# First superstep of a two-layer expert kernel: all expert_u rows in two ticks, more expert_v rows, and earlier

**Profile.** The page is one execution under the profiler, slowest core; times in us unless marked ns, Lnnn a source line. Parts: engine busy times, 40 slices in busy tenths (PEclk is TensorE's granted clock), DMA queues, the critical chain, the costliest instruction groups (busy, mean ns, idle before and its releaser), DMA issues.

```text
span 3460.6 us, 23572 instructions
## 1 busy us (share of the span) xinstructions
PE 2353.6 (68%) x7198; PEld 782.6 (23%) x7198; DVE 2173.9 (63%) x5644; ACT 268.9 (8%) x515; POOL 2152.5 (62%) x2184
## 2 busy tenths in 40 slices
PE   7223886567875874688978276667798845766598
PEld 6111222121212221122212121212232212111122
DVE  3898287776666777635467776963626877745500
ACT  3000100100000000001100000000010000000000
POOL 0456566656676665667566656666756765667665
PEclk9656898688987987799999688778899977987799
DMA  6589798999899999997898989999789989999998
GB/s 239 222 312 345 269 367 336 347 353 377 328 380 357 361 377 411 409 410 288 309 370 317 378 328 384 366 360 372 286 304 357 348 345 352 368 385 392 369 378 329
DMA packets 331593, 1201.35 MB, mean 347 GB/s; under 512 B 40898, under 2 KB 41290, under 8 KB 329418
## 3 DMA queue, kind: packets, MB, share of 16 engines
q0 software_dynamic: 313344, 1140.99, 86.9%
q1 hardware_dynamic: 17034, 49.94, 3.8%
q10 hardware_dynamic: 1088, 8.91, 0.6%
HBM read 1188.82 MB, written 10.87 MB: 347 GB/s over the span
## 4 chain that ended last, share of the span: by engine, by line
POOL 32%; DVE 18%; issue 15%; another core or an unknown queue 15%; PE 13%; DMA 5%; ACT 1%; ACTq 0%; DVEq 0%; POOLq 0%
POOL rows L591 32%; DVE rows L1436 8%; PE acc L990 6%; DMA rows<-in_expert_v,idsT 3%; DVE work L1165 2%; PE psB L933 2%; PE psA L805 1%; DMA rows<-in_expert_u,ids 1%; DVE work L1251 1%; DMA w_in_sb<-in_w_in 1%; DVE work L1244 1%; DVE work L1241 1%; DVE work L1285 0%; DVE work L1291 0%
## 5 line engine op out<-in xcount | busy, mean ns | idle before, releaser
L990 PE MATMUL acc<-rows,strip 128*32 128x512 f32 x4352 | 1566.5, 652 | 570.0 <-DMA rows<-in_expert_v,idsT 392.3
L1436 DVE CUSTOM_DVE_ANT_0 rows<-rows,psH 128x1024 f32<-128x1024 f32 x1088 | 1290.7, 1219 | 354.5 <-DMA rows<-in_expert_u,ids 246.2
L591 POOL DMA_INDIRECT rows<-in_expert_v,idsT x1088 | 1116.7, 1026 | 630.6 <-issue 284.6
L591 POOL DMA_INDIRECT rows<-in_expert_u,ids x1088 | 1034.7, 951 | 662.2 <-issue 316.1
L990 PEld LDWEIGHTS acc<-rows,strip 128*32 128x32 f32 x4352 | 352.5, 115 | 1673.8 <-issue 1084.5
L1165 DVE SCALAR_TENSOR_TENSOR work<-zbuf,chan,work 128x128 f32<-128x128 f32 (+1 forms) x870 | 217.2, 325 | 21.3 <-DVE work L1165 15.7
L805 PE MATMUL psA<-w_out_sb,hT 128*128 128x512 f32 x320 | 161.1, 646 | 25.4 <-ACTq L668 25.4
L1443 DVE TENSOR_TENSOR x_out<-acc,x_out 128x1024 f32<-128x1024 f32 (+1 forms) x10 | 12.2, 1220 | 260.2 <-PE acc L990 177.9
L933 PE MATMUL psB<-w_q_sb,hT 128*128 128x512 f32 x288 | 143.5, 649 | 33.1 <-issue 17.0
L841 PE MATMUL psB<-w_in_sb,hT 128*128 128x512 f32 x288 | 137.8, 628 | 27.1 <-DVE hT L1147 27.1
L858 PE MATMUL psA<-w_in_sb,hT 128*128 128x512 f32 x288 | 138.0, 629 | 0.0
(11 more groups left out here) (184 smaller groups left out, 1351.6 us busy)
## 6 DMA issues: line engine op xcount, KB each, us to landing
rows<-in_expert_u,ids POOLq DMA_INDIRECT x1088
rows<-in_expert_v,idsT POOLq DMA_INDIRECT x1088
w_in_sb<-in_w_in ACTq DMA_DIRECT2D x4, 2176.0 KB, 23.8
w_in_sb<-in_w_in SPq DMA_DIRECT2D x4, 2176.0 KB, 28.0
w_out_sb<-in_w_out SPq DMA_DIRECT2D x2, 4096.0 KB
w_q_sb<-in_w_q SPq DMA_DIRECT2D x2, 4096.0 KB
x_out<-x_mid SPq DMA_DIRECT2D x10, 512.0 KB
x_mid<-x_mix SPq DMA_DIRECT2D x8, 512.0 KB
```

The lines of the kernel that those rows point to most:

```text
L591: nc.gpsimd.indirect_dma_start(out=rows[:, j, :], out_offset=None, in_=table[:, :], in_offset=bass.IndirectOffsetOnAxis(ap=index, axis=0))\
L990: last = nc.tensor.matmul(acc[LS * a:LS * (a + 1), half:half + 512], strip[:, first:first + LS], rows[:, at % RING, half:half + 512], star ...
L1436: nc.vector.tensor_tensor_reduce(rows[:, j, :], rows[:, j, :], psH[:, :], 1.0, 0.0, ALU.mult, ALU.add, dots[:, r:r + 1]).then_inc(s_free[j ...
```

**Timings so far.**

| | us | share of the span |
|---|---|---|
| median of 3 runs | 3460.44 (3457.12 to 3462.47) | |
| profiled execution, time | 3462.72 | |
| its span | 3460.6 | |
| TensorE matmul busy | 2353.6 | 68% |
| VectorE busy | 2173.9 | 63% |
| GpSimd busy | 2152.5 | 62% |
| ScalarE busy | 268.9 | 8% |
| DMA queue of the row fetches, of 16 engines' span | | 86.9% |

**Computes.**

```
def mixer(h, ...):
    p = h @ w_in                       # u_pool, c_val, c_gate, s_h, s_b, s_c
    z = c_val * sigmoid(c_gate)
    zc = causal_depthwise(z, w_dw)     # width 31
    y_b = silu(layer_norm(zc + b_dw, ln_g, ln_b))
    out = concat([y_a, y_b, y_c]) @ w_out

def peer(h, w_q, sub_keys, expert_u, expert_v):
    q = (t @ w_q).reshape(T, 8, 2, 64)
    s = einsum('thpd,hpnd->thpn', q, sub_keys)
    ...                                # top 16 of each half, top 16 of their sums: ids, gates
    act = gelu(einsum('td,thkd->thk', xb, expert_u[ids]))
    return einsum('thk,thkd->td', gates * act, expert_v[ids])
```

**Modification.** All 104 u rows of item 0 that superstep 0 takes now belong to ticks 1 and 2, where they belonged to ticks 1 to 7. VectorE therefore takes them before it sets `hT` of the second tile in tick 3. The dot products of item 0 end in tick 3, so GELU is in tick 3 (it was 8), the product with the gates in 4 (8), and the turn of the coefficients in 5 (9). Superstep 0 fetches v rows 0 to 111 from tick 6 on, where it fetched 0 to 95 from tick 10 on. Superstep 1 fetches the other 16 in its ticks 0 to 24, where it fetched 32.

```diff
+U_FIRST = [0, 1, 1] + [0] * 39
 U_WEIGHT = [0, 5, 5, 6, 7, 7, 7, 7, 1, 1, 1, 1, 2] + [5] * 11 + [7, 7, 0, 0] + [0] * 14
...
-V_FIRST = [0] * 8 + [11, 17, 12, 12, 8, 5, 5, 3, 3, 3, 8, 3, 3, 3, 3, 3, 11, 11, 4] + [9] * 12 + [0, 0, 1]
+V_FIRST = [0] * 6 + [8, 8, 11, 14, 12, 12, 8, 5, 5, 3, 3, 3, 8, 3, 3, 3, 3, 3, 11, 11, 4] + [9] * 12 + [0, 0, 1]
...
-U_END = [8, 26, 26, 26, 8, 26, 26, 8, 26, 26]
+U_END = [3, 26, 26, 26, 8, 26, 26, 8, 26, 26]
...
-AT_ONCE = {GELU: 0, WEIGH: 0, TURN: 1}
-
-V_PLAN = {0: [(10, 42, 0, 0, 96)], 1: [(0, 25, 0, 96, 128), (29, 42, 1, 0, 56)],
+
+V_PLAN = {0: [(6, 42, 0, 0, 112)], 1: [(0, 25, 0, 112, 128), (29, 42, 1, 0, 56)],
...
     def u_at(n, tick):
-        return [("u", n, r) for r in share(U_WEIGHT, 0, U_END[n], 0, picks(n), tick)] if 0 <= n < ITEMS else []
+        return [("u", n, r) for r in share(U_WEIGHT if n else U_FIRST, 0, U_END[n], 0, picks(n), tick)] if 0 <= n < ITEMS else []
 
 
     def taken_at(n, tick):
         if n:
             return u_at(n, tick)
-        return [("u", 0, r) for r in share(U_WEIGHT, 0, U_END[0], TAKEN, KPICK, tick)]
+        return [("u", 0, r) for r in share(U_FIRST, 0, U_END[0], TAKEN, KPICK, tick)]
...
     def ended(n, tick, ago):
-        return [n] if n < ITEMS and tick == U_END[n] + (ago if n else AT_ONCE[ago]) else []
+        return [n] if n < ITEMS and tick == U_END[n] + ago else []
```

**Outcome.** Slower: a run takes 0.9% more time than it did.

| | before | after |
|---|---|---|
| median of 10 runs | 3460.04 us (3448.77 to 3464.62) | 3488.63 us (3477.78 to 3504.69) |
| ratio to before, 95% interval | | 1.009 (1.0069 to 1.0111) |
| span of the profiled execution | 3460.6 us | 3489.5 us |
| superstep 0, superstep 1 | 311.4, 318.4 us | 353.4, 302.7 us |

The kernel became 0.9% slower, 24 to 38 us. The forecast was 6 us faster.

What follows compares the result with a forecast made beforehand. The prediction took row fetches to set the pace where the change acts: +16 us in superstep 0 and -22 us in superstep 1 sum to -6 us, later supersteps unchanged. Forecast 3454 us, range 3438 to 3472.

Steps and rivals of the forecast that it cites:

- +16 us for superstep 0: Superstep 0, up to the second tile's mean: late first projection moves the mean to 374 us, 16 us later.
- Moving the u rows into ticks 1 and 2 cannot end them sooner: Superstep 0's u rows: fetches at 1.38 us each set the pace, last issued near 309 us in both kernels.
- The chain from the last u row over the projection and the convolution: Second tile: gated product done at 340 us, then 32 us and 2 us of pooling and history: mean at 374 us.
- The 29 v rows ahead of the mean: TensorE before the second tile's mean: about 29 v rows instead of 11, so the ring isn't full during the convolution.
- The convolution followed almost undisturbed: Kernel before, second tile: GELU at 326 us, mean's matmuls at 357.8 us, some 32 us later.
- The rest of superstep 0 behind the mean keeps its length: Superstep 0 after the mean: some 83 rows left against 85, so its length stays.
- Superstep 1 loses 16 rows: Superstep 1, held by fetches: 16 rows fewer at 1.38 to 1.52 us each save 22 to 24 us.
- The strongest way to the other side: Late projection costs 20 us, superstep 1 gives back half its 22 us: 3469 us; slower by over 0.2%: chance 0.30.

**Why the prediction was wrong.**

The main cause of the 0.9% (median 3460.0 to 3488.6 us) is that the change moved the second tile's first projection out from under the u fetches into a time in which nothing can be fetched. The last u row is used at 324.1 us before and at 321.3 us after. Behind it the ring of 13 buffers fills with v rows, and GpSimd stops until TensorE uses one, which stands behind the projection in TensorE's order. The convolution follows, and its taps (one multiply-add each) hold the issues of GpSimd. From the last u row to the last tap it took 34 us before, with the DMA engines idle for 19 us of it, and 54 us after, with 40 us idle. With the projection put back under the u rows, the early v rows starting one tick later, and the 112 v rows kept, the ratio fell from 1.009 to 1.0018.

The second part of the cause is the hold by the taps. With the projection left late and the convolution's running sums in PSUM, so that the taps held no issue, the ratio was 1.0024. Each remedy alone takes back most of the loss, so the two costs can't be added up: both act on the idle time of the same stretch. With both remedies the ratio was 0.9992 (0.9976 to 1.0008). That isn't the kernel before restored, as the kernel before pays for a hold of 13.95 us itself.

The idle time of the DMA engines in this stretch (its length times one minus the DMA share) goes with the time of the kernel in all eight kernels:

| kernel | idle, us | ratio to the kernel before |
|---|---|---|
| projection put back, sums in PSUM | 15 | 0.9992 |
| before | 19 | 1 |
| before, with only 16 v rows moved | 20 | 1.0019 |
| changed, projection put back | 25 | 1.0018 |
| changed, sums in PSUM | 27 | 1.0024 |
| changed | 40 | 1.0090 |
| changed, 112 v rows from tick 10 on | 43 | 1.0077 |
| changed, v rows as before | 44 | 1.0071 |

It doesn't order the last three among themselves, nor the three at 20 to 27 us; there the intervals of the ratios overlap. The rows behind the table that are not shown above are these, of the kernels with only the 16 v rows moved, with the changed kernel's sums in PSUM, with v rows from tick 10 on, and with v rows as before:

```profile
327.00:360.90 33.90, 12.63 (x64) 5.05 (x65) 28.42 (x104) 3.01 (x9) 23.58 (x9) 0.60 0.40 145
...
322.50:375.00 52.50, 46.64 (x184) 19.89 (x185) 30.26 (x108) 4.88 (x10) 16.03 (x18) 0.91 0.48 172
...
323.20:375.50 52.30, 40.48 (x152) 19.23 (x153) 30.86 (x112) 5.90 (x12) 14.03 (x6) 0.89 0.18 71
...
323.80:377.90 54.10, 40.39 (x147) 19.07 (x148) 30.68 (x110) 5.89 (x12) 14.06 (x6) 0.88 0.18 70
```

The step of the forecast that failed is its +16 us for superstep 0, where 42 us were measured. It priced superstep 0 by the work of the engines up to the second tile's mean, and not by the fetches that don't go out meanwhile. So it let TensorE take 29 v rows ahead of the mean, where it had taken 11, at no cost, and put the mean at 374 us. The mean started at 399.4 us. Fewer rows ahead of it don't mend this: with the u rows moved and the v rows as before, 11 rows stood ahead and the mean started at 377.4 us, but then the rest of superstep 0 took 146.6 us in place of 133.0, and superstep 0 was still 31 us longer than before. The missing 26 us are most of the 35 us between forecast and result; superstep 1 gave back 6 us less than forecast, and the supersteps behind it lost another 4.

Point by point:

- "Moving the u rows into ticks 1 and 2 cannot end them sooner": nearly so. The last one was used at 321.3 us and not 324.1. The DMA engines were 0.98 to 0.99 busy under them in both orders, so the move had little to gain.
- The chain from the last u row over the projection and the convolution, added up to 374 us: the last tap ended at 374.7 us, but by luck. The projection started at 326.4 us and not at 317. From there to the first tap it took 20.5 us where the forecast had 23, and the convolution stretch took 28 us where it had 34. The errors cancelled. The clock isn't what made the projection costly: 16.9 us against 15.5 before, although the granted clock from 212 to 311 us was 0.50 (the 1.2 GHz level) with TensorE idle, against a mean of 0.67 before.
- The 29 v rows ahead of the mean, counted as help because the ring then doesn't stand full: this belongs to the failed step. In program order these rows stand in front of the mean, and the ring has 13 buffers, so 16 of them had to wait for freed ones. The ring stood full until 349 us, then three fetches were issued, and the next issue took 17.35 us under the taps. With the running sums in PSUM the same taps held no issue, the mean came at 386.7 us and superstep 0 took 337.6 us and not 353.4.
- "The convolution followed almost undisturbed" in the kernel before: true of the taps and not of the fetches. The kernel before shows the hold in its own trace (an issue of 13.95 us from 344.5 us, while 69 taps run from 339.4 to 357.6 us). The forecast read the DMA share of the long stretch (0.83) and not what filled its gaps.
- The rest of superstep 0 behind the mean keeps its length: right, 134.3 us before and 133.0 after.
- "Superstep 1 loses 16 rows", worth 22 to 24 us: it used 16 rows fewer and was 15.7 us shorter, so the term was too large by a third. A row has no fixed price either. With nothing but the plan of the 16 rows changed, TensorE used 8 rows fewer in superstep 1, which took 321.1 us against 318.4, and the ratio was 1.0019 (1.0004 to 1.0035). Moved rows are not saved rows: they pay only where they fill idle time of the DMA engines in the superstep that takes them, and the change made that idle time longer.
- The strongest way to the other side, a late projection at 20 us and half of superstep 1's gain, 3469 us in all: right in its direction. But superstep 0 lost 42 us and not 20, for it too had the 29 rows ahead of the mean at no cost.

What stays open: in the two kernels with early u rows whose v rows start in tick 10, the mean started right behind the taps (377.4 and 374.8 us), and yet the ratios were 1.0071 and 1.0077. There the chip fetched almost nothing from 340 to 380 us (shares 0.03 and 0.09), so the rows were late behind the mean. So an early mean isn't enough. How the loss is split between the two supersteps wasn't explained. In the four kernels whose v rows start in tick 6 or 7 superstep 1 took 303 to 312 us, and in the four from tick 10 on 316 to 328 us. Of these four, the two with 16 rows fewer planned for superstep 1 took longer (321 and 328 us) than the other two (318 and 316 us).

The taps are told by the Trainium skill too, on the page "SBUF — State Buffer", section "SBUF: two separate sides": VectorE and GpSimd share a port pair that one of them holds exclusively, and a VectorE operation with two SBUF inputs holds it against a GpSimd operation that reads SBUF. This case agrees: taps with two SBUF inputs held an issue, which reads its row numbers from SBUF, for 17.35 us, and taps with one SBUF and one PSUM input left it at 0.94 us. That page of the Trainium skill has the hold last one instruction. Here it lasted to the end of a whole row of taps of 0.27 us each.

**What to carry to other kernels.**

Where fetches set the pace, price a new order by the idle time of the DMA engines that it opens or closes, from the last use of one kind of row to the first free buffer of the next, and not by the end of one engine's work. Count rows that are moved between stages as gain only for the idle time they fill. Rows that stand ahead of a step in program order are free only as far as the ring already holds them. Put work that frees no buffer (here a projection) under fetches that are already being used up. And look in the trace for single long issues on GpSimd: here they stood beside VectorE operations with two SBUF inputs, and a running sum in PSUM removed them while the taps kept their speed.

**What the runs showed of the hardware.**

- A row of back-to-back operations on VectorE can hold one GpSimd issue until the whole row is over, and not for one operation: 69 taps of about 0.27 us each, and one issue of 17.35 us. In the six kernels with these taps in SBUF the held issue ended 0.8 us after the last tap, whenever it had started (it was 10.16 to 17.35 us long).
- Not every issue under such a row is held. In the kernel with the projection put back the taps start at 343.42 us; an issue at 344.06 us took 1.05 us, and the next, at 345.42 us, took 17.02. What decides which one is held wasn't tried.
- The kernel before has two more rows of 69 taps, in supersteps 4 and 7, each with such an issue. They are in the changed kernel too (16.77 and 17.02 us) and no part of the difference, and what they cost wasn't tried:

```profile
1584.86 16.77 POOL L591 DMA_INDIRECT rows<-in_expert_v,idsT  x1 [0.31 <-issue]
...
2468.95 17.04 POOL L591 DMA_INDIRECT rows<-in_expert_v,idsT  x1 [0.30 <-issue]
```

- Where groups of up to 27 taps alternate with the products of u rows, which read one input from PSUM, the longest issue in the kernel before was 6.00 us.
- In the four kernels in which TensorE had been idle for 139 to 141 us, the projection started 2.9 to 4.8 us after `hT` was set, and in the kernel before, with 24 us of idle time, 0.06 us after. What delays the start wasn't tried. GELU on ScalarE came 3.0 to 4.6 us after the last u row where ScalarE had idled 139 to 140 us, but also 2.2 us after it in the kernel before, with 57 us of idle time.
